# Adding expert outputs to the accumulators: tokens by columns turned into columns by tokens

## The chip, the cores and the metric

The kernel runs on one core of a Trainium2 chip. The metric is the device time of one launch in microseconds. Engine names in the profile: PE is TensorE's products, PEld its loads of the stationary operand, DVE VectorE, ACT ScalarE, POOL GpSimd, SP SyncE (which here issues the weight transfers).

## The reference, cut to what matters

One step of a two-layer decoder (a gated linear attention layer, then a sparse attention layer) for 256 prompt tokens and 8 sample tokens that share all weights. Each layer ends in a mixture of experts, and this is the part that matters here:

```python
def moe_ffn(h, ...):                     # x: 264 tokens x 1024
    s = jax.nn.sigmoid(x @ w_router)     # 64 experts, 8 chosen for a token
    ...
    y = routed_experts(x, eidx, wsel, w_gate, w_up, w_down) + swiglu(x, ws_gate, ws_up, ws_down)

def routed_experts(...):
    def body(y, inp):
        e, toks, wr = inp
        out = swiglu(x[toks], w_gate[e], w_up[e], w_down[e]) * wr[:, None]
        return y.at[toks].add(out), None

xp = xp + gt2p[:, None, :] * moe_ffn(...)     # prompt tokens, one gate vector
xs = xs + gt2s[:, None, :] * moe_ffn(...)     # sample tokens, a gate vector each
```

D_MODEL is 1024, EXPERT_FF 256, everything is float32. The next layer's norm, or the final norm, follows.

## The kernel before

The activations are kept turned: xT holds 1024 columns as KT = 8 blocks of 128 partitions, with 264 tokens along the free axis. A layer's expert stage (pe_experts, and functions of the same name for the other engines) works through blocks of CAP = 64 tokens of one expert. Two such blocks make a pair, whose 128 gathered token rows lie in xg and, turned, in xgT. The 64 experts of a layer are 32 pairs; blocks of experts with more than 64 tokens form overflow pairs, whose number is read at run time. The main loop goes over 4 experts (u = 0 to 3) per iteration, with four ring slots of weights that SyncE fills, each refilled once the y signal of the expert that used it has come.

For one expert, pe_body does this on TensorE, in this order:
- gate and up product (L1205): the 64 tokens are the stationary operand, 256 columns of weights stream, 16 products in two column halves of the array; ScalarE takes the silu (L1468), VectorE multiplies to hm (L1409);
- meanwhile part of the add of the pair before (pe_add_pair);
- transpose of hm (L1216), ScalarE copies it to hTt (L1470);
- meanwhile, in the first expert of a pair, half of the turn of the next pair's rows (pe_turn_half, L1164), in the second the rest of the add;
- the down product (L1230), after which ScalarE copies y to ysb (L1478, L1479);
- in the first expert, the other half of the turn (L1164).

Adding a pair's output to the right tokens is a product too. OH (VectorE, L1413) has a row for each of the pair's 128 rows and a column for each of the 264 tokens: it holds the routing weight where the row belongs to the token, and zero elsewhere. ysb holds the pair's output, 128 rows of 1024 columns. pe_add makes OH the stationary operand and streams ysb: for each of two blocks of 128 tokens and each of two halves of 512 columns one product with 128 stationary columns (L1172, chunks 0 to 3), and for the eight sample tokens two products with eight stationary columns, which stand in different column groups of the array (L1176, chunk 4). The sums stay in five of the eight PSUM banks for the whole layer, tokens on partitions. Before the first pair, the shared expert's output shT is put there by products with the identity (L1266, L1267).

The sums are tokens by columns, but xT is columns by tokens. So after the last pair pe_combine, dve_combine and act_combine bring the sums to SBUF (L1444 on ScalarE, L1420 and L1422 on VectorE), turn them back (L1281, L1287, L1291), and VectorE adds them to xT with the gates (L1427, L1430, L1433, L1437). Each L1437 raises ffn_added, for which ScalarE waits before it squares a block of xT (L484); TensorE sums the squares for the next norm (L496).

ScalarE and VectorE also wait for the signal "added", which the last product of an add raises: VectorE before it writes the next OH over the same buffer, ScalarE before it writes ysb.

Of the kernel before, what the change touches and what calls it, by code (L numbers as in the profile page):

```python
# [153 lines left out]
def build(nc, ins, outs):  # L154
    ctx = ExitStack()
    with ctx:
# [839 lines left out]
        eid, npr = tk(NOV).bitcast(I32), tk(1).bitcast(I32)  # L996
        nprf = tk(1)
        mix8 = tk(KT, DEC)
        accS = xgT[0].rearrange("p k c -> p (k c)")[0:40, 0:512]
        wr = mrow[:, 0:KT * NE].rearrange("p (k e) -> p k e", k=KT)  # L1000
        rb = mrow[:, 512:512 + NE]

# [161 lines left out]
                ins_ = pe.transpose(PS[:, 6, k * P:(k + 1) * P], xv[:, 4 * half + k, :], K["ident"])  # L1164
            ins_.then_inc(M(l, "tx"), 1)

        def pe_add(par, parts):

            for c in parts:
                if c < 4:  # L1170
                    T, j = c // 2, c % 2
                    ins_ = pe.matmul(PS[:, c, :], OH[par][:, T * P:(T + 1) * P], ysb[par][:, 512 * j:512 * j + 512],  # L1172
                                     start=False, stop=True, skip_group_check=True)
                else:
                    for j in range(2):
                        ins_ = pe.matmul(PS[32 * j:32 * j + DEC, 4, :], OH[par][:, SEQ:TOK], ysb[par][:, 512 * j:512 * j + 512],  # L1176
                                         start=False, stop=True, skip_group_check=True)
            return ins_

        def pe_add_pair(l, m, par, parts):  # L1180

            if 0 in parts:
                wait_alone(pe, M(l, "ysb"), m * 2 + 2)
                pe.wait_ge(M(l, "oh"), m + 1)
            ins_ = pe_add(par, parts)
            if 4 in parts:
                ins_.then_inc(M(l, "added"), 1)

        def pe_body(l, i, n, h2, u, s, wsem, wval, over):

            b = u % 2
            par = 1 if over else u // 2
            last = None if isinstance(h2, int) and h2 == 0 else h2 - 1

            def add(*chunks):
                if last is not None:
                    pe_add_pair(l, last, 1 if over else 1 - par, chunks)
            if b == 0:
# [54 lines left out]
        def pe_experts(l):  # L1253
# [7 lines left out]
                    pe_body(l, i, n, h2, u, s, S(f"slot_loaded{s}"), i * 48 + 48 * first, over)  # L1261
            pe.wait_ge(S("sh_out"), PER["sh_out"] * l + KT)
            for k in range(KT):
                j, c = k // 4, slice(P * (k % 4), P * (k % 4) + P)
                for T in range(2):
                    pe.matmul(PS[:, 2 * T + j, c], shT[:, k, T * P:(T + 1) * P], K["ident"], start=(k % 4 == 0), stop=True, skip_group_check=True)  # L1266
                pe.matmul(PS[32 * j:32 * j + DEC, 4, c], shT[:, k, SEQ:TOK], K["ident"], start=(k % 4 == 0), stop=True, skip_group_check=True)  # L1267
# [6 lines left out]
            pe_add(1, (4,)).then_inc(S("acc"), 1)  # L1274
            pe_add(1, (0, 1)).then_inc(S("acc"), 1)
            pe_add(1, (2, 3)).then_inc(S("acc"), 1)

        def pe_combine(l):
            pe.wait_ge(S("acc_row0"), l + 1)
            for k in range(KT):  # L1280
                m = pe.transpose(PS[:, k // 4, P * (k % 4):P * (k % 4) + P], ysb[0][:, k * P:(k + 1) * P], K["ident"])  # L1281
                if k % 4 == 3:
                    m.then_inc(S("acc_T"), 1)
            pe.wait_ge(S("acc_row1"), 2 * l + 1)
            for k in range(KT):
                q = slice(32 * (k // 4), 32 * (k // 4) + DEC)
                m = pe.transpose(PS[:, 4 + 2 * (k // 4), DEC * (k % 4):DEC * (k % 4) + DEC], accS[q, P * (k % 4):P * (k % 4) + P], K["ident"][q, q])  # L1287
            m.then_inc(S("acc_T"), 1)
            pe.wait_ge(S("acc_row1"), 2 * l + 2)
            for k in range(KT):  # L1290
                m = pe.transpose(PS[:, 2 + k // 4, P * (k % 4):P * (k % 4) + P], ysb[1][:, k * P:(k + 1) * P], K["ident"])  # L1291
                if k % 4 == 3:
                    m.then_inc(S("acc_T"), 1)

        def dve_shared(l):

# [119 lines left out]
            dve.wait_ge(M(l, "gathered1"), n2 * 16 + (NE // 4 + 1) * 16)  # L1416

        def dve_combine(l):
            dve.wait_ge(S("acc"), 3 * l + 1)
            dve.tensor_copy(accS, PS[0:40, 4, :]).then_inc(S("acc_row1"), 1)  # L1420
            dve.wait_ge(S("acc"), 3 * l + 3)
            dve.tensor_copy(ysb[1].rearrange("p (b n) -> p b n", b=2), PS[:, 2:4, :]).then_inc(S("acc_row1"), 1)  # L1422
            turned = lambda T, k: PS[:, 2 * T + k // 4, P * (k % 4):P * (k % 4) + P]
            for k in range(KT):
                if k % 4 == 0:
                    dve.wait_ge(S("acc_T"), 5 * l + (k // 4 + 1))
                dve.scalar_tensor_tensor(out=xT[:, k, 0:P], in0=turned(0, k), scalar=modT2[:, l, 40 + k, 0:1], in1=xT[:, k, 0:P], op0=ALU.mult, op1=ALU.add)  # L1427
            dve.wait_ge(S("acc_T"), 5 * l + 3)
            for j in range(2):
                ins_ = dve.tensor_tensor(mix8[:, 4 * j:4 * j + 4, :], PS[:, 4 + 2 * j, 0:4 * DEC].rearrange("p (k t) -> p k t", t=DEC),  # L1430
                                         modT2[:, l, 40 + 4 * j:44 + 4 * j, 1:9], ALU.mult)
            dv(ins_)
            dve.tensor_tensor(xT[:, :, SEQ:TOK], xT[:, :, SEQ:TOK], mix8, ALU.add)  # L1433
            for k in range(KT):
                if k % 4 == 0:
                    dve.wait_ge(S("acc_T"), 5 * l + (k // 4 + 4))
                dve.scalar_tensor_tensor(out=xT[:, k, P:SEQ], in0=turned(1, k), scalar=modT2[:, l, 40 + k, 0:1],  # L1437
                                         in1=xT[:, k, P:SEQ], op0=ALU.mult, op1=ALU.add).then_inc(S("ffn_added"), 1)
            dve.wait_ge(S("ffn_added"), KT * (l + 1))
            dve.sem_inc(S("x_new"), 1)  # L1440

        def act_combine(l):
            act.wait_ge(S("acc"), 3 * l + 2)
            act.copy(ysb[0].rearrange("p (b n) -> p b n", b=2), PS[:, 0:2, :]).then_inc(S("acc_row0"), 1)  # L1444


        def act_route(l):
# [731 lines left out]
        def _(pe_):  # L2179
# [6 lines left out]
            pe_gla()  # L2186
            pe_route(0)
            pe_experts(0)
            pe_combine(0)
            pe_norm(2, norm_sq, 5)  # L2190
            pe_dsa()
            pe_route(1)
            pe_experts(1)
            pe_combine(1)
            pe_norm(4, norm_sq, 5)
            pe_final()

# [28 lines left out]
        def _(act_):  # L2226
# [5 lines left out]
            act_route(0)  # L2232
            act_ada(1)
            act_experts(0)
            act_combine(0)
# [5 lines left out]
            act_combine(1)  # L2241
            act_norm(4, norm_sq, 5)

        @block.gpsimd
# [45 lines left out]
```

## Time and profile before

| | us |
|---|---|
| median of 3 runs | 1975.85 (1974.13 to 1976.91) |
| the profiled execution, its own time | 1975.85 |
| its span, first to last instruction | 1974.0 |
| PE busy | 1769.8 (90%) |
| PEld busy | 1031.2 (52%) |
| ACT busy | 439.3 (22%) |
| DVE busy | 399.1 (20%) |
| bytes moved | 552.28 MB, mean 280 GB/s |

The page of the profile gives such totals, and slices of the span. The two expert stages lie at about 385 to 980 us and 1375 to 1950 us; the rest is the projections, the attentions and the routing. An f32 product appears as two matmul instructions with a weight load each (a "pass"), a transpose as one. The mean duration of a matmul is longer than the distance to the next, as they are pipelined; what a stretch costs is better read from the chain of work that ended last, whose pieces add up to the time.

### The profile page before, as it was taken

The numbers are of one execution on the slowest core, as the hardware profiler recorded it, in microseconds if no ns is written. First come the engines' busy times: TensorE is split into PE (matmuls) and PEld (weight loads), VectorE is DVE, ScalarE is ACT, GpSimd is POOL, SyncE is SP. The second block draws the span as 40 slices with busy tenths as digits, with TensorE's granted clock in tenths as the row PEclk, the third lists the DMA queues.
The fourth block names the chain that finished last, engine by engine and source line by source line (L and its number), as shares of the span: only waits on it lengthen the run. The fifth ranks groups of instructions, "written<-read, shape, count | busy, mean of one in ns | idle before, by whom it ended". The sixth has DMA issues, their size and how long they took to land.

```text
span 1974.0 us, 28166 instructions
## 1 busy us (share of the span) xinstructions
PE 1769.8 (90%) x11026; PEld 1031.2 (52%) x11026; DVE 399.1 (20%) x1207; ACT 439.3 (22%) x958; POOL 161.9 (8%) x229
## 2 busy tenths in 40 slices
PE   6998986899999999999869737868999999999997
PEld 4676574544444444444447525656544444444444
DVE  3123444200000000000134734256000000000003
ACT  2211011022222222222212113110222222222222
POOL 0002100000000000000103050000000000000000
PEclk9899777799999999999979857867999999999998
DMA  9846435979999999997552120061799999999980
GB/s 364 323 167 220 173 115 190 396 314 387 390 390 394 384 383 387 387 391 313 205 190 86 62 79 0 24 260 72 285 397 393 389 395 386 385 389 389 390 324 22
DMA packets 139024, 552.28 MB, mean 280 GB/s; under 512 B 19407, under 2 KB 36637, under 8 KB 104662
## 3 DMA queue, kind: packets, MB, share of 16 engines
q1 hardware_dynamic: 120562, 513.82, 66.7%
q0 software_dynamic: 15392, 34.66, 5.0%
q10 hardware_dynamic: 3012, 3.00, 0.5%
q8 instruction: 41, 0.67, 0.1%
q14 instruction: 17, 0.14, 0.0%
HBM read 562.74 MB, written 8.60 MB: 289 GB/s over the span
## 4 chain that ended last, share of the span: by engine, by line
PE 77%; DVE 6%; ACT 2%; issue 2%; another core or an unknown queue 1%; DMA 1%; ACTq 0%; SPq 0%; DVEq 0%; POOLq 0%; POOL 0%
PE PS L1205 24%; PE PS L1172 13%; PE PS L1230 13%; PE PS L1164 4%; PE PS L1176 3%; PE PS L757 3%; PE PS L436 2%; PE PS L1702 2%; PE PS L1706 1%; PE PS L1090 1%; PE PS L1074 1%; PE PS L1742 1%; PE PS L1216 1%; PE PS L1100 1%
## 5 line engine op out<-in xcount | busy, mean ns | idle before, releaser
L1205 PE MATMUL PS<-ring,arena 128*64 128x256 f32 x4288 | 490.6, 382 | 4.6 <-DMA ring<-in_moe_w_down 3.0
L1205 PEld LDWEIGHTS PS<-ring,arena 128*64 128x64 f32 x4288 | 304.3, 137 | 185.9 <-issue 43.3
L1172 PE MATMUL PS<-arena 128*128 128x512 f32 x536 | 264.8, 617 | 0.0
L1230 PE MATMUL PS<-ring,arena 128*64 128x512 f32 x1072 | 259.6, 605 | 0.7 <-ACT arena L1470 0.7
L1409 DVE TENSOR_TENSOR arena<-arena,PS 128x128 f32<-128x128 f32 x134 | 38.5, 288 | 1066.2 <-ACT arena L1468 1066.2
L1172 PEld LDWEIGHTS PS<-arena 128*128 128x128 f32 x536 | 90.9, 189 | 116.5 <-issue 116.5
L1230 PEld LDWEIGHTS PS<-ring,arena 128*64 128x64 f32 x1072 | 65.0, 136 | 141.5 <-issue 79.1
L1478 ACT COPY arena<-PS 64x512 f32<-64x512 f32 x134 | 77.4, 578 | 266.6 <-PE PS L1230 266.6
L1496 POOL COPY arena<-arena 128x1 int32 (+1 forms) x71 | 13.0, 183 | 1385.6 <-PE PS L1164 1030.5
L1164 PEld LDWEIGHTS PS<-cst,arena 128*128 128x128 f32 x552 | 71.8, 192 | 74.6 <-issue 72.7
L1468 ACT ACTIVATE arena<-PS 128x128 f32<-128x128 f32 x134 | 37.1, 277 | 322.1 <-PE PS L1205 322.1
L1164 PE MATMUL PS<-cst,arena 128*128 128x128 f32 x552 | 91.2, 288 | 1.4 <-ACT arena L1485 1.4
L1485 ACT COPY arena<-PS 128x512 f32<-128x512 f32 x138 | 80.8, 586 | 49.0 <-PE PS L1164 47.3
L604 PE MATMUL PS<-hT,ring 128*128 128x264 f32 x384 | 88.5, 388 | 0.3 <-DVE modT L472 0.3
L1470 ACT COPY arena<-PS 128x128 f32<-128x128 f32 x134 | 35.5, 265 | 225.7 <-PE PS L1216 225.7
L604 PEld LDWEIGHTS PS<-hT,ring 128*128 128x128 f32 x384 | 72.0, 190 | 14.6 <-issue 2.5
L1479 ACT COPY arena<-PS 64x512 f32<-64x512 f32 x134 | 77.9, 581 | 1.6
L1498 POOL DMA_INDIRECT arena<-h_rows,arena x71 | 72.2, 1017 | 61.5 <-POOL arena L1496 60.3
L1176 PE MATMUL PS<-arena 128*8 128x512 f32 x268 | 69.1, 594 | 3.1 <-ACT arena L1485 3.1
L436 PE MATMUL PS<-ring,cT 128*32 128x256 f32 x768 | 67.5, 522 | 1.7 <-DMA ring<-in_w_ada 1.0
L757 PE MATMUL PS<-shT,ring 128*128 128x264 f32 x256 | 62.2, 401 | 0.9 <-DVE shT L2055 0.6
L757 PEld LDWEIGHTS PS<-shT,ring 128*128 128x128 f32 x256 | 50.4, 198 | 11.1 <-DVE shT L2055 1.0
(461 smaller groups left out, 1463.7 us busy)
## 6 DMA issues: line engine op xcount, KB each, us to landing
ring<-in_moe_w_gate SPq DMA_DIRECT2D x134, 1024.0 KB, 4.9
ring<-in_moe_w_up SPq DMA_DIRECT2D x134, 1024.0 KB, 6.9
ring<-in_moe_w_down SPq DMA_DIRECT2D x134, 1024.0 KB, 9.1
ring<-in_w_ada SPq DMA_DIRECT2D x32, 1152.0 KB
ring<-in_w_ada SPq DMA_DIRECT2D x16, 768.0 KB
ring<-in_gla_w_in SPq DMA_DIRECT2D x8, 1152.0 KB
ring<-in_dsa_w_in SPq DMA_DIRECT2D x6, 1024.0 KB
arena<-in_state_gla POOLq DMA_DIRECT2D x8, 512.0 KB, 5.9
```

Source lines behind the costliest of these rows:

```text
L436: m = pe.matmul(PS[32 * g:32 * g + 32, b + t // 2, 256 * (t % 2):256 * (t % 2) + 256], cT[:, 2 * g + kk, :], wide(s)[:, 2 * g + kk, 256 * ...
L604: m = pe.matmul(PS[:, b, 0:TOK], w8_[:, k, (m_ % 6) * P:(m_ % 6 + 1) * P], hT[:, k, 0:TOK], start=(k == 0), stop=(k == KT - 1))
L757: m = pe.matmul(PS[:, 4 + k % 4, 0:TOK], w3[:, kk, (k % 2) * P:(k % 2 + 1) * P], src[:, kk, :], start=(kk == 0), stop=(kk == KT - 1))
L1164: ins_ = pe.transpose(PS[:, 6, k * P:(k + 1) * P], xv[:, 4 * half + k, :], K["ident"])
L1172: ins_ = pe.matmul(PS[:, c, :], OH[par][:, T * P:(T + 1) * P], ysb[par][:, 512 * j:512 * j + 512], start=False, stop=True, skip_group_chec ...
L1176: ins_ = pe.matmul(PS[32 * j:32 * j + DEC, 4, :], OH[par][:, SEQ:TOK], ysb[par][:, 512 * j:512 * j + 512], start=False, stop=True, skip_gr ...
L1205: m = pe.matmul(PS[64 * half:64 * half + 64, 5, 0:256].rearrange("p (g n) -> p g n", g=2), rows[:, k, CAP * b:CAP * b + CAP], gu[:, :, k, ...
L1230: m = pe.matmul(PS[64 * j:64 * j + 64, 7, :], hTt[b][:, kk * CAP:(kk + 1) * CAP], ring[:, s, 2, kk * D + 512 * j:kk * D + 512 * j + 512], ...
L1478: act.copy(ysb[par][q, 0:512], PS[0:CAP, 7, :])
L1479: act.copy(ysb[par][q, 512:D], PS[CAP:P, 7, :]).then_inc(M(l, "ysb"), 1)
L1485: act.copy(xgT[into][:, 4 * half:4 * half + 4, :].rearrange("p k c -> p (k c)"), bank(6)).then_inc(M(l, "xgT"), 1)
L1498: pool.indirect_dma_start(out=xg[into], out_offset=None, in_=hrow_d[l], in_offset=IndirectOffsetOnAxis(ap=gi[:, into:into + 1], axis=0), b ...
```

## The change

The roles of the two operands of the add are swapped. ysb, 128 columns at a time, is now the stationary operand, and OH streams: 256 prompt tokens in one product and eight sample tokens in another, for each k of eight. The sums come out as columns by tokens, as xT has them: banks 0 to 3 hold the prompt's (two k to a bank), bank 4 the sample's. The start from shT is written the same way, with the identity as the stationary operand. pe_combine and act_combine go, accS too; dve_combine reads the accumulators directly, the sample first, then eight additions of 256 columns, each of which raises ffn_added. There is one signal acc per layer instead of three.

The eight k of an add are spread over the two experts of the next pair in another way: k 0 and 1 after the first expert's gate and up product, 2 and 3 after the second half turn at its end, 4 and 5 after the second expert's gate and up product, 6 and 7 after its transpose. In an overflow pair 0 to 3 and 4 to 7 stand in the first expert.

```diff
-        def pe_add(par, parts):
-            for c in parts:
-                if c < 4:
-                    T, j = c // 2, c % 2
-                    ins_ = pe.matmul(PS[:, c, :], OH[par][:, T * P:(T + 1) * P], ysb[par][:, 512 * j:512 * j + 512],
-                                     start=False, stop=True, skip_group_check=True)
-                else:
-                    for j in range(2):
-                        ins_ = pe.matmul(PS[32 * j:32 * j + DEC, 4, :], OH[par][:, SEQ:TOK], ysb[par][:, 512 * j:512 * j + 512],
-                                         start=False, stop=True, skip_group_check=True)
-        def pe_add_pair(l, m, par, parts):
+        def pe_add_pair(l, m, par, chunks):
...
+            for k in chunks:
+                rows = ysb[par][:, k * P:(k + 1) * P]
+                pe.matmul(PS[:, k // 2, 256 * (k % 2):256 * (k % 2) + SEQ], rows, OH[par][:, 0:SEQ], start=False, stop=True, skip_group_check=True)
+                ins_ = pe.matmul(PS[:, 4, DEC * k:DEC * k + DEC], rows, OH[par][:, SEQ:TOK], start=False, stop=True, skip_group_check=True)
+            if KT - 1 in chunks:
                 ins_.then_inc(M(l, "added"), 1)
...
             if over:
                 if b == 0:
-                    add(0, 1)
+                    add(0, 1, 2, 3)
             elif b == 0:
                 add(0, 1)
             else:
-                add(2, 3)
+                add(4, 5)
...
             if over and b == 0:
-                add(2, 3, 4)
+                add(4, 5, 6, 7)
...
             else:
-                add(4)
+                add(6, 7)
...
             elif not over and b == 0:
                 pe_turn_half(l, h2 + 1, 1 - par, i + par, 1)
+                add(2, 3)
...
             for k in range(KT):
-                j, c = k // 4, slice(P * (k % 4), P * (k % 4) + P)
-                for T in range(2):
-                    pe.matmul(PS[:, 2 * T + j, c], shT[:, k, T * P:(T + 1) * P], K["ident"], start=(k % 4 == 0), ...)
-                pe.matmul(PS[32 * j:32 * j + DEC, 4, c], shT[:, k, SEQ:TOK], K["ident"], start=(k % 4 == 0), ...)
+                pe.matmul(PS[:, k // 2, 256 * (k % 2):256 * (k % 2) + SEQ], K["ident"], shT[:, k, 0:SEQ], start=(k % 2 == 0), ...)
+                pe.matmul(PS[:, 4, DEC * k:DEC * k + DEC], K["ident"], shT[:, k, SEQ:TOK], start=(k == 0), ...)
...
         def dve_combine(l):
...
+            dve.wait_ge(S("acc"), l + 1)
+            dv(dve.tensor_tensor(mix8, PS[:, 4, 0:KT * DEC].rearrange("p (k t) -> p k t", k=KT), modT2[:, l, 40:48, 1:9], ALU.mult))
+            dv(dve.tensor_tensor(xT[:, :, SEQ:TOK], xT[:, :, SEQ:TOK], mix8, ALU.add))
             for k in range(KT):
+                dve.scalar_tensor_tensor(out=xT[:, k, 0:SEQ], in0=PS[:, k // 2, 256 * (k % 2):256 * (k % 2) + SEQ], scalar=modT2[:, l, 40 + k, 0:1],
+                                         in1=xT[:, k, 0:SEQ], op0=ALU.mult, op1=ALU.add).then_inc(S("ffn_added"), 1)
```

What this does to the order on TensorE is shown at two places. In these rows a product counts once, whatever its passes; the names are output, then streamed and stationary operand (arena holds xgT, ysb, OH, hm and hTt), and the numbers are the output's. First a place in the loop of layer 0, from the down product of a pair's first expert to the add after the second expert's gate and up product, before:

```order
L1230 MATMUL PS<-ring,arena 64x512 x4
L1161 ISA
L1164 MATMUL PS<-cst,arena 128x128 x4
L1205 MATMUL PS<-ring,arena 64x256 x16
L1172 MATMUL PS<-arena 128x512 x2
```

And the same stretch in the changed kernel (L1219 is the down product, L1163 the turn, L1194 the gate and up product):

```order
L1219 MATMUL PS<-ring,arena 64x512 x4
L1160 ISA
L1163 MATMUL PS<-cst,arena 128x128 x4
L1173 MATMUL PS<-arena 128x256
L1174 MATMUL PS<-arena 128x8
L1173 MATMUL PS<-arena 128x256
L1174 MATMUL PS<-arena 128x8
L1194 MATMUL PS<-ring,arena 64x256 x16
L1173 MATMUL PS<-arena 128x256
L1174 MATMUL PS<-arena 128x8
L1173 MATMUL PS<-arena 128x256
L1174 MATMUL PS<-arena 128x8
```

Two k of the add (L1173 and L1174 each twice) now stand between the half turn and the gate and up product, and two more take the place of the two products of 512 columns.

The second place follows at once: the add after the second expert's gate and up product, its transpose, the rest of the add and its down product, before:

```order
L1172 MATMUL PS<-arena 128x512 x2
L1215 REGISTER_ALU
L1216 MATMUL PS<-cst,arena 128x128
L1176 MATMUL PS<-arena 8x512 x2
L1230 MATMUL PS<-ring,arena 64x512 x4
```

And in the changed kernel:

```order
L1173 MATMUL PS<-arena 128x256
L1174 MATMUL PS<-arena 128x8
L1173 MATMUL PS<-arena 128x256
L1174 MATMUL PS<-arena 128x8
L1204 REGISTER_ALU
L1205 MATMUL PS<-cst,arena 128x128
L1173 MATMUL PS<-arena 128x256
L1174 MATMUL PS<-arena 128x8
L1173 MATMUL PS<-arena 128x256
L1174 MATMUL PS<-arena 128x8
L1219 MATMUL PS<-ring,arena 64x512 x4
```

The two products with eight stationary columns (L1176) have become two k, each a product of 256 and one of eight streamed columns, and with that eight loads of 128 stationary columns. The start from shT changes alike: three products per k (two with 128 and one with eight rows of output, 128 columns streamed in each) are now one of 256 and one of eight streamed columns.

## Rows read from the trace of the kernel before

**Rows 1.** The page's head: span and instructions.
```profile
span 1974.0 us, 28166 instructions
```

**Rows 2.** Table by stretches: busy us (instructions), granted clock, DMA share, GB/s.
```profile
450.00:900.00 450.00, 450.00 (x2714) 219.91 (x2713) 26.79 (x81) 122.22 (x268) 32.24 (x54) 1.00 0.99 389
```

**Rows 3.** Chain of work, one expert pair: start us, us, engine, tile, line.
```profile
500.50 1.92 PE PS L1172 x4
502.42 0.11 PE PS L1216
502.52 0.44 PE PS L1164 x4
502.96 1.87 PE PS L1230 x8
504.83 0.64 PE PS L1164 x4
505.47 3.60 PE PS L1205 x32
509.07 1.91 PE PS L1172 x4
510.99 0.11 PE PS L1216
511.10 0.96 PE PS L1176 x4
512.06 1.87 PE PS L1230 x8
513.93 3.45 PE PS L1205 x32
```

**Rows 4.** Groups by shape: count | busy us, mean ns | idle before.
```profile
L1172 PE MATMUL PS<-arena 128*128 128x512 f32 x536 | 264.8, 617 | 0.0
```

**Rows 5.** Chain of work in the second layer's attention.
```profile
1240.98 0.43 PE PS L1856 x2
1241.41 0.12 PE PS L1857 x2
1241.53 0.54 PE PS L1856 x2
```

**Rows 6.** Table by stretches, three microseconds of that attention.
```profile
1241.00:1244.00 3.00, 3.00 (x20) 2.73 (x20) 0.00 (x0) 0.58 (x1) 0.00 (x0) 1.00 0.00 0
```

**Rows 7.** Timeline of the weight loads, start of the program.
```profile
34.33 1.41 PEld L447 LDWEIGHTS PS<-cst,mrow 128*128 128x128 f32 x12 [1.63 <-ACT mrow L467]
```

**Rows 8.** Timeline of TensorE, first expert of layer 0, where no add stands.
```profile
402.41 0.33 PE L1216 MATMUL PS<-cst,arena 128*128 128x128 f32 x1 [0.69 <-DVE arena L1409]
```

**Rows 9.** Chain of work at the end of layer 0's experts.
```profile
977.40 6.46 DMA arena<-h_rows,arena
...
989.00 6.74 PE PS L496 x16
```

**Rows 10.** Chain of work at the end of layer 1's experts.
```profile
1944.65 1.03 PE PS L1176 x4
...
1952.64 0.21 DVE arena L1430 x2
...
1953.10 0.27 DVE xT L1437
...
1953.87 5.53 PE PS L496 x16
```

**Rows 11.** Groups by shape, VectorE: one gated addition of 256 columns.
```profile
L532 DVE SCALAR_TENSOR_TENSOR xT<-PS,modT,xT 128x256 f32<-128x256 f32 x16 | 7.7, 484 | 53.6 <-PE PS L757 53.6
```

**Rows 12.** Chain of work at the head of layer 1's experts.
```profile
1374.29 1.22 PE PS L1266 x4
1375.51 0.53 PE PS L1267 x2
...
1384.74 0.66 PE PS L1164 x4
```

More of the change, by code:

```diff
@@ L998, in build @@
         mix8 = tk(KT, DEC)
-        accS = xgT[0].rearrange("p k c -> p (k c)")[0:40, 0:512]
         wr = mrow[:, 0:KT * NE].rearrange("p (k e) -> p k e", k=KT)
@@ L1165, in pe_turn_half @@
             ins_.then_inc(M(l, "tx"), 1)
-        def pe_add(par, parts):
-            for c in parts:
-                if c < 4:
-                    T, j = c // 2, c % 2
-                    ins_ = pe.matmul(PS[:, c, :], OH[par][:, T * P:(T + 1) * P], ysb[par][:, 512 * j:512 * j + 512],
-                                     start=False, stop=True, skip_group_check=True)
-                else:
-                    for j in range(2):
-                        ins_ = pe.matmul(PS[32 * j:32 * j + DEC, 4, :], OH[par][:, SEQ:TOK], ysb[par][:, 512 * j:512 * j + 512],
-                                         start=False, stop=True, skip_group_check=True)
-            return ins_
-        def pe_add_pair(l, m, par, parts):
-            if 0 in parts:
+        def pe_add_pair(l, m, par, chunks):
+            if 0 in chunks:
                 wait_alone(pe, M(l, "ysb"), m * 2 + 2)
                 pe.wait_ge(M(l, "oh"), m + 1)
-            ins_ = pe_add(par, parts)
-            if 4 in parts:
+            for k in chunks:
[3 more added lines that the diff above has]
+            if KT - 1 in chunks:
                 ins_.then_inc(M(l, "added"), 1)
@@ L1263, in pe_experts @@
             for k in range(KT):
-                j, c = k // 4, slice(P * (k % 4), P * (k % 4) + P)
-                for T in range(2):
-                    pe.matmul(PS[:, 2 * T + j, c], shT[:, k, T * P:(T + 1) * P], K["ident"], start=(k % 4 == 0), stop=True, skip_group_check=True)
-                pe.matmul(PS[32 * j:32 * j + DEC, 4, c], shT[:, k, SEQ:TOK], K["ident"], start=(k % 4 == 0), stop=True, skip_group_check=True)
+                pe.matmul(PS[:, k // 2, 256 * (k % 2):256 * (k % 2) + SEQ], K["ident"], shT[:, k, 0:SEQ], start=(k % 2 == 0), stop=True, skip_group_check=True)
+                pe.matmul(PS[:, 4, DEC * k:DEC * k + DEC], K["ident"], shT[:, k, SEQ:TOK], start=(k == 0), stop=True, skip_group_check=True)
             pe_turn_half(l, 0, 0, 0, 0)
@@ L1273, in pe_experts @@
             pe.wait_ge(M(l, "oh"), n2 + NE // 2)
[L1274 to L1279, printed above, removed]
-            for k in range(KT):
[L1281 to L1293, printed above, removed]
+            for k in range(KT):
+                rows = ysb[1][:, k * P:(k + 1) * P]
+                pe.matmul(PS[:, k // 2, 256 * (k % 2):256 * (k % 2) + SEQ], rows, OH[1][:, 0:SEQ], start=False, stop=True, skip_group_check=True)
+                m = pe.matmul(PS[:, 4, DEC * k:DEC * k + DEC], rows, OH[1][:, SEQ:TOK], start=False, stop=True, skip_group_check=True)
+            m.then_inc(S("acc"), 1)
         def dve_shared(l):
@@ L1418, in dve_combine @@
         def dve_combine(l):
[L1419 to L1423, printed above, removed]
-            for k in range(KT):
[L1425 to L1438, printed above, removed]
+            dve.wait_ge(S("acc"), l + 1)
+            dv(dve.tensor_tensor(mix8, PS[:, 4, 0:KT * DEC].rearrange("p (k t) -> p k t", k=KT), modT2[:, l, 40:48, 1:9], ALU.mult))
+            dv(dve.tensor_tensor(xT[:, :, SEQ:TOK], xT[:, :, SEQ:TOK], mix8, ALU.add))
+            for k in range(KT):
+                dve.scalar_tensor_tensor(out=xT[:, k, 0:SEQ], in0=PS[:, k // 2, 256 * (k % 2):256 * (k % 2) + SEQ], scalar=modT2[:, l, 40 + k, 0:1],
+                                         in1=xT[:, k, 0:SEQ], op0=ALU.mult, op1=ALU.add).then_inc(S("ffn_added"), 1)
             dve.wait_ge(S("ffn_added"), KT * (l + 1))
             dve.sem_inc(S("x_new"), 1)
-        def act_combine(l):
-            act.wait_ge(S("acc"), 3 * l + 2)
-            act.copy(ysb[0].rearrange("p (b n) -> p b n", b=2), PS[:, 0:2, :]).then_inc(S("acc_row0"), 1)
         def act_route(l):
@@ L2188, in _ @@
             pe_experts(0)
-            pe_combine(0)
             pe_norm(2, norm_sq, 5)
@@ L2193, in _ @@
             pe_experts(1)
-            pe_combine(1)
             pe_norm(4, norm_sq, 5)
@@ L2234, in _ @@
             act_experts(0)
-            act_combine(0)
             act_norm(2, norm_sq, 5)
@@ L2240, in _ @@
             act_experts(1)
-            act_combine(1)
             act_norm(4, norm_sq, 5)
```

## The prediction

> **What bounds the kernel now.** I read the page first for the span, 1974.0 us [rows 1]; the launch's own time was 1975.85 us, so 1.85 us lie around the span, and 1975.85 is also the median of the three timed runs. The second view is the table by stretches. In the middle of the first expert loop the matmul engine is busy for all of 450 us at full clock, its granted 1.00, while VectorE and ScalarE work 27 and 122 us of it. The DMA engines are busy too, 0.99 of the time at 389 GB/s [rows 2]. The reader is to see two limits close together there, and must ask which ends last. That is answered by the third view, the chain of work that ended last, over one pair of experts: every piece of it is TensorE, from 500.50 to 517.38, 16.88 us, with no wait between the pieces [rows 3]. So the weights are always there in time, TensorE's own instruction stream sets the pace, and a microsecond more or less in a pair appears in the span, except that a large gain would run into the DMA soon. The last thing to see is the number of pairs: L1172 has 536 passes, eight to a pair, so 67 pairs over both layers [rows 4]. Two of these adds are the last ones of a layer and stand outside the loops, so 65 are inside.
>
> **The change in the loop.** An f32 product shows in the trace as two passes, each with a load of the stationary operand in front. What the old add costs per pair is in the chain: two pieces of L1172 at 1.91 us, and L1176 at 0.96 us [rows 3], 4.78 us. In each 1.91 are four passes of 512 columns. How much is the passes and how much the entry from the half-width products of L1205? The two-pass product with half as many columns, 256, takes 0.43 us in a steady stream (the piece at 1240.98) [rows 5]; so a pass of 512 takes 0.43, four take 1.71, and 0.20 is entry.
>
> The new add has the same columns for the prompt: eight products of 256 columns, 8 x 0.43 = 3.42 us, against 4 x 0.85 = 3.42 before. Nothing is won or lost on that part. The sample part is where the change costs. Before, the eight tokens were the stationary operand (8 columns to load) and 512 columns of ysb streamed past, for 0.96 us. Now ysb's 128 columns are the stationary operand, and only eight columns stream past it; it is loaded anew for each of 16 passes. The trace has that shape: in the attention of the second layer L1856 streams 256 columns and L1857 one column past the same 128x128 stationary operand, and both load it again. There the chain gives 0.12 us for the passes of L1857 and 0.54 for those of L1856 after them, 0.66 us together [rows 5] and the pattern repeats up to 1244, at granted clock 1.00 [rows 6]. So the small product costs 0.66 - 0.43 = 0.23 us, about twice the 0.11 us in which one load of 128 columns follows the next (12 loads of L447 in 1.41 us, with 9 columns streamed between them [rows 7]). That is the reason I give it: a long product hides the next load behind itself, a product of one, eight or nine columns hides nothing. Eight columns instead of one change no load, and I take 0.66.
>
> The Trainium skill, "TensorE: Matmul & The Clock Gate", section "LDWEIGHTS (loading the stationary operand)", states the same and speaks against the change: the time of a load goes with the columns of the stationary operand, and not with its rows or with what is streamed afterwards. By its formula 128 columns give an estimate of 107 ns; the trace agrees with 0.11 us.
>
> By positions in the pair, a segment being two of the eight k, 2 x 0.66 = 1.31 us:
> - after the gate and up product of each expert: 0.20 entry + 1.31 = 1.51 instead of 1.91, twice, -0.80;
> - after the second half turn of the first expert (L1164, 0.64 before L1205 follows): a segment that was not there, +1.31;
> - after the transpose of the second expert: 1.31 and up to 0.11 for the first load instead of 0.96, so +0.35 to +0.46. I take +0.37.
> Sum +0.88 us per pair. Over 65 pairs, +57.2 us; the overflow bodies have all eight k in one body and come to the same sum.
>
> What could be hidden or uncovered there: the 0.40 us shorter segment after L1205 is cover for the path through ScalarE and VectorE to hm. Where nothing covers it, TensorE waits 0.69 us for hm [rows 8]; 1.51 us cover it still. The path to hT is covered by the half turn as before, and by the longer segment in the second expert. "added" still fires ahead of the down product of the second expert, so neither ScalarE's copies to ysb nor VectorE's OH get it later within a pair. The queue of SyncE only sees its y signals 5% further apart, so the DMA gets slack and brings no new wait.
>
> Bounds of the pair: if the entries in front of segments went away as well, the sum would be 1.31 x 4 - 4.58 = +0.66; if each load took more, as the 1.41 us of twelve allow with the last one's end counted in (0.12 each), plus a fresh entry of 0.1 after each small group, +1.1. That is +43 to +71 us.
>
> **The change outside the loop.** After the last expert of a layer: before, TensorE's last adds started at 1944.65, then came copies, transposes and sixteen additions, and the next norm's products (L496) started at 1953.87 [rows 10]. Now the eight k take 0.1 + 8 x 0.66 = 5.35 us and end at 1950.0; VectorE starts 0.2 later; the sample's instructions took 0.46 us (1952.64 to 1953.10), and from the first addition to L496 it was 0.77 us [rows 10]. The first addition is now 256 columns wide, 0.48 us as in L532 [rows 11], some 0.2 more, so L496 starts at 1950.2 + 0.46 + 0.97 = 1951.6, 2.2 us earlier. In the first layer VectorE's start hangs on a transfer, the last gather, which runs from 977.40 for 6.46 us, to 983.87 [rows 9]. The last adds would be done before that, so VectorE starts at 983.9, and L496 at 985.4 instead of 989.00, 3.6 us earlier. Together -5.8 us. The norm itself takes 5.53 and 6.74 us at a clock that had fallen (eight products of 264 columns at the full one would be 8 x 0.44 = 3.5). With a shorter idle time ahead of it the clock may stay up: that makes the far end -11 us, of which I count nothing.
>
> At the head of a layer, the shared expert's result is put in the accumulators: 10.45 us (1374.29 to 1384.74) for eight k of three products with 128 columns each, and the first k takes 1.75 us, since the clock is low at first [rows 12]. Now it is 256 and 8 columns: 10.45 x 2/3 = 7.0, and eight small products of at least 0.23, 1.8, so 8.8 us, -1.7 us in each layer, -3.4 together (bounds: -5, when the low clock ends early enough, and 0, when the loads are slower at the low clock by as much as the streams are).
>
> Sum: 1974.0 + 57.2 - 5.8 - 3.4 = 2022.0, and with 1.85 around it 2023.9. I write 2023. Low end 1974 + 43 - 11 - 5 + 1.85 = 2003; high end 1974 + 71 - 5 + 0 + 1.85 = 2042.
>
> **The rivals.** (1) The small product is nearly free, and the kernel gets faster. Mechanism: the second load of ysb, or both, is drawn ahead behind the 256 columns, as all others are. Then the pair's adds are 4 segments of 0.86, plus 0.2 entry twice and 0.1 once, 3.9 us, against 4.78: -0.9 us per pair, 16.0 us. The DMA would cut that: 0.99 busy at 389 GB/s leaves a few per cent at most [rows 2]; say -0.7 kept, -45 - 9 + 1975.85 = about 1922 us. The sign turns where a small product costs under some 0.12 us (0.88 / 8 less than 0.23). Against it: rows 5 have just this pattern, and one small product costs 0.23 in each of its repetitions, with nothing waited for. For it: only that L1857 streams one column, and L1173's neighbours differ.
> The Trainium skill, same page, sections "Wait — 56ns, not 53.3ns?" and "Step-by-step: what each phase is for", says that loads are pulled ahead of running products into a background buffer, and that products start no closer than about 25 ns however small they are; an estimate from it alone is 2 x 25 = 50 ns for the small product, on this rival's side. The trace's 0.23 us does not agree with it, because a load cannot hide behind a stream of a few nanoseconds.
> (2) The gain at the ends decides: the adds cost the same as before (+0.0 to +0.1 per pair), and only the -9 us of the ends remain, about 1967 to 1974. This needs a small product of 0.12 us, which no row with a 128-column f32 load shows.
> (3) Slower by more: the low clock. If the loops' many short products let the granted clock fall, each 16.88 us pair would stretch by microseconds, and the time would pass 2050. Against it: rows 6, 1.00 in a stretch made of nothing but this pattern.
>
> **How the numbers follow.** The forecast 0.89; rival 1 0.05; rival 2 0.02; rival 3 0.04. The range for 8 in 10 is 2005 to 2038, the bounds of the unit costs a little cut. About 0.2%, 4 us, is what a measurement of this kernel can tell from no change. Faster by over that: rival 1 and half of rival 2, 0.06. Within it 0.01 to 0.02. Slower 0.92.
>
> **What would show it.** In the new chain over a pair in the loop: the 256-column pieces at 0.54 and the eight-column pieces at 0.12, four segments of 1.3 us, the pair at 17.7 to 17.8 us instead of 16.88, all of it TensorE; DMA below 0.95 busy in the loop and clock 1.00. At the layer's end, L496's successor 2 to 4 us after VectorE's first sample instruction, and no copies or transposes; at the head 9 us for the accumulators' start. It would be wrong if the eight-column rows stood closer than 0.1 us to their neighbours, if a wait for ACT or DMA came into the pair's chain, or if the clock in the loop were below 1.00.

## The result, and the profile after

The changed kernel took 2010.31 us at the median of four runs (2007.05 to 2012.34), against 1976.38 us of the kernel before in the same series. The ratio is 1.0166, with a 95% interval of 1.0141 to 1.0192: slower by 34 us. Measured once more, on another occasion, it was 2003.99 against 1974.31 us, 1.0160 (1.0131 to 1.0189): slower by 30 us. The profiled execution of the first series was one of its short ones: 2000.2 us, with a span of 1998.3, 24.3 more than in [rows 1]. The first experiment comes back to that difference between executions.

The table by stretches of the changed kernel, for the stretch of [rows 2] (columns as there), shows the same limit as before:

```profile
450.00:900.00 450.00, 450.00 (x3155) 298.47 (x3154) 25.12 (x77) 118.01 (x258) 31.06 (x52) 1.00 0.95 376
```

TensorE is busy for all of the 450 us at granted clock 1.00. The weight loads (second busy figure) went from 220 to 298 us, and the DMA's rate fell from 389 to 376 GB/s. The pair takes longer, and the loads of the stationary operand are what grew.

The page's groups (count, busy us, mean ns) say where they are: L1173 streams the prompt's 256 columns, L1174 the sample's eight.

```profile
L1173 PE MATMUL PS<-arena 128*128 128x256 f32 x1040 | 338.9, 413 | 0.0
...
L1174 PEld LDWEIGHTS PS<-arena 128*128 128x128 f32 x1040 | 197.6, 190 | 26.8
L1173 PEld LDWEIGHTS PS<-arena 128*128 128x128 f32 x1040 | 159.4, 193 | 48.9 <-issue 48.9
L1174 PE MATMUL PS<-arena 128*128 128x8 f32 x1040 | 147.9, 214 | 0.0
```

There are as many passes of eight columns as of 256, 1040 each in the loops (65 pairs x 8 k x 2 passes), and each has its own load of 128 columns. The mean of 190 ns is longer than the distance from one load to the next, since they overlap.

The chain of work over one pair (columns as in [rows 3], from one first expert's down product to the next) is the place to read the cost:

```profile
500.51 1.87 PE PS L1219 x8
502.38 0.64 PE PS L1163 x4
503.02 0.43 PE PS L1173 x2
503.45 0.12 PE PS L1174 x2
503.57 0.53 PE PS L1173 x2
504.11 0.12 PE PS L1174 x2
504.23 3.60 PE PS L1194 x32
507.83 0.63 PE PS L1173 x2
508.46 0.12 PE PS L1174 x2
508.58 0.53 PE PS L1173 x2
509.12 0.12 PE PS L1174 x2
509.24 0.16 PE PS L1205
...
517.95 1.87 PE PS L1219 x8
```

From 500.51 to 517.95 it is 17.44 us, against 16.88 in [rows 3], +0.56 us. The pieces are the four segments of the add: 1.41 us after each L1194 (0.63 + 0.12 + 0.53 + 0.12) and 1.21 us at the two other places (0.43 + 0.12 + 0.53 + 0.12), 5.24 us together, against 4.78 in [rows 3]. The transpose of hm (L1205) has 0.16 instead of 0.11, twice; it now follows a small product, and in the kernel without these (below) it has 0.11 again. The rhythm 0.43 or 0.53, then 0.12, is that of [rows 5].

65 pairs x 0.56 = 36.4 us. The rest of the span's difference is found by the stages. An expert stage runs here from the first product of a layer's fill of the accumulators to the first of the next norm (L496):

| stage of the profiled executions, us | before | after | difference |
|---|---|---|---|
| experts of layer 0 | 603.94 | 612.71 | +8.8, of which 33 pairs +18.5 |
| from that norm to layer 1's fill | 385.29 | 382.52 | -2.8 |
| experts of layer 1 | 579.58 | 597.81 | +18.2, of which 32 pairs +17.9 |
| last norm and output | 20.13 | 20.10 | 0.0 |

Beside the pairs, 9.7 us were given back in layer 0 and nothing on balance in layer 1 in this execution. In layer 0 the head has 4.9 of it (first down product 13.18 us after the fill's start, before 18.07) and the end 2.9. Most of the other 1.9 stands at an overflow pair at the layer's end, ahead of which TensorE waits for weights in both kernels (3.03 us before, 2.63 after). Its first gate and up product took 5.36 us before, partly at the lower clock (0.56 on the mean from 957 to 960 us), and 3.67 after. Of the -2.8 in the middle, 1.2 are the norm's products, 5.53 us long instead of the 6.74 of [rows 9]. At the end of layer 1 the chain is the short one that the code promises, answering to [rows 10]:

```profile
1971.17 0.69 PE PS L1264 x2
1971.87 0.12 PE PS L1265 x2
...
1976.45 0.13 PE PS L1265 x2
...
1976.69 0.24 DVE arena L1393
...
1976.95 0.24 DVE xT L1394
...
1977.21 0.49 DVE xT L1396
...
1977.73 0.43 ACT arena L484
...
1978.20 5.53 PE PS L496 x16
```

From the start of the last adds to L496 it is 7.03 us, against 9.22 in [rows 10]: 2.2 us less, as worked out. The head of layer 1, though, eats this up. There the fill is as long as before, answering to [rows 12]:

```profile
1380.39 1.22 PE PS L1254 x2
1381.61 0.23 PE PS L1255 x2
...
1390.80 0.96 PE PS L1163 x4
...
1394.30 5.51 PE PS L1194 x32
```

The fill takes 10.41 us to 1390.80, and the first expert's gate and up product takes 5.51 us, where it took 3.69 before. The first down product stands 20.81 us after the fill's start, before 18.33: the head of layer 1 costs 2.5 us more than before. The table by stretches gives the reason, the granted clock. First come ten microseconds of the changed kernel, all at the lower level; then the 26 us from the fill's start, first in the kernel before and then in the changed one:

```profile
1380.00:1390.00 10.00, 9.61 (x30) 8.26 (x31) 0.33 (x3) 0.00 (x0) 2.44 (x4) 0.50 0.15 41
...
1374.00:1400.00 26.00, 22.70 (x138) 14.22 (x138) 1.14 (x5) 4.45 (x10) 4.83 (x8) 0.87 0.24 79
...
1380.00:1406.00 26.00, 23.48 (x111) 16.76 (x113) 0.95 (x5) 4.04 (x8) 4.83 (x8) 0.65 0.13 35
```

The clock's mean was 0.87 there before and 0.65 after. The low stretch ended about 6 us after the fill's start before, and about 18 us after it now.

### The profile page after: what moved, and what is told of

Its sections match the earlier page's. It is cut to its first block, busy times and chain, and to the rows that moved or that the text cites. A ratio compares the mean times of both kernels' runs of the same rounds, so it can differ in the third digit from the quotient of the medians.

```text
span 1998.3 us, 30662 instructions
## 1 busy us (share of the span) xinstructions
PE 1794.7 (90%) x12286; PEld 1245.9 (62%) x12286; DVE 393.8 (20%) x1185; ACT 438.3 (22%) x956; POOL 162.3 (8%) x229
## 4 chain that ended last, share of the span: by engine, by line
PE 78%; DVE 6%; issue 3%; ACT 2%; another core or an unknown queue 1%; DMA 0%; ACTq 0%; SPq 0%; DVEq 0%
PE PS L1194 24%; PE PS L1173 14%; PE PS L1219 12%; PE PS L1163 4%; PE PS L1174 3%; PE PS L757 3%; PE PS L436 2%; PE PS L1657 2%; PE PS L1661 1%; PE PS L1205 1%; PE PS L1089 1%; PE PS L1073 1%; PE PS L1697 1%; PE PS L1099 1%
## 5 line engine op out<-in xcount | busy, mean ns | idle before, releaser
L1194 PE MATMUL PS<-ring,arena 128*64 128x256 f32 x4288 | 490.7, 382 | 4.2 <-DMA ring<-in_moe_w_down 2.6
L1194 PEld LDWEIGHTS PS<-ring,arena 128*64 128x64 f32 x4288 | 304.0, 137 | 179.9 <-issue 44.4
L1173 PE MATMUL PS<-arena 128*128 128x256 f32 x1040 | 338.9, 413 | 0.0
L1219 PE MATMUL PS<-ring,arena 128*64 128x512 f32 x1072 | 259.6, 605 | 0.7 <-ACT arena L1425 0.7
L1174 PEld LDWEIGHTS PS<-arena 128*128 128x128 f32 x1040 | 197.6, 190 | 26.8
L1173 PEld LDWEIGHTS PS<-arena 128*128 128x128 f32 x1040 | 159.4, 193 | 48.9 <-issue 48.9
L1174 PE MATMUL PS<-arena 128*128 128x8 f32 x1040 | 147.9, 214 | 0.0
L1219 PEld LDWEIGHTS PS<-ring,arena 128*64 128x64 f32 x1072 | 65.0, 136 | 87.1 <-issue 76.5
L1163 PEld LDWEIGHTS PS<-cst,arena 128*128 128x128 f32 x552 | 73.0, 194 | 56.4 <-issue 54.4
L1163 PE MATMUL PS<-cst,arena 128*128 128x128 f32 x552 | 92.6, 291 | 1.4 <-ACT arena L1440 1.4
```

What stands on the lines that cost most here:

```text
L1173: pe.matmul(PS[:, k // 2, 256 * (k % 2):256 * (k % 2) + SEQ], rows, OH[par][:, 0:SEQ], start=False, stop=True, skip_group_check=True)
L1174: ins_ = pe.matmul(PS[:, 4, DEC * k:DEC * k + DEC], rows, OH[par][:, SEQ:TOK], start=False, stop=True, skip_group_check=True)
```

## Experiments

The open questions were these. Is a small product's price its exposed loads (theory A)? Why was the pair's +0.88 too much? What do the ends give, and what does the clock take back (theory B)? And can the sample's sums be had at less cost?

**The changed kernel again.**

> The changed kernel once more, for a second profiled execution. Theory A (loads): the pair in the loop is 17.44 us again, within 0.02, in any execution, since it is TensorE's own stream at full clock. Theory B (clock): what differs between the profiled execution (2000.2 us) and the timed median (2010.3) is the granted clock at the head of a layer's experts (385 to 400 us and 1380 to 1400 us) and in the stages with gaps; a second trace should show another time for those pieces (5.4 us in layer 0 and 10.4 us in layer 1 in the first trace) and the loop unchanged. If instead the pair's time differs, B falls and something in the loop varies. Median expected 2006 to 2012 us.

Measured: 2003.99 us at the median, 1998.88 to 2011.82; 1.0160 (1.0131 to 1.0189). The pair is 17.44 us again. From the fill's first product to the first of the turn behind it, the head of layer 0 took 6.93 us, where the first trace had 5.27, as three of its eight k ran wholly or partly at the lower clock; in layer 1 it took 10.26 in both. Stage by stage the loops agree within 0.1 us (599.53 and 599.47 us from the first down product to the norm in layer 0). So in these two the loops do not vary, and the clock at the heads does. Both are short executions, though (spans of 1998.3 and 1997.0 us), and no trace of a long one was had. What speaks for the clock there too: over sixteen executions of the first series, those of 2000 us had a mean granted clock of 0.927 to 0.930, those of 2010 to 2015 us one of 0.917 to 0.923. And the trace of the next kernel, whose fill is the same, shows a slower head of layer 0: the clock was low there for 19 us, and the first down product stands 21.61 us after the fill's start, not 13.18. That the whole spread of 13 us is of this kind is an inference.

**Without the small products.** The loops' L1174 is left out, so the sample tokens get no more than the last pair's share of the routed experts' output:

```diff
                 pe.matmul(PS[:, k // 2, ...], rows, OH[par][:, 0:SEQ], ...)
-                ins_ = pe.matmul(PS[:, 4, DEC * k:DEC * k + DEC], rows, OH[par][:, SEQ:TOK], ...)
```

> Leaves out, in the loops, the eight-column products of the add (the routed experts' part of the sample tokens); the last add of a layer keeps them. Theory A (a small product hides no load): each costs 0.22 to 0.23 us, so the pair falls from 17.44 by 1.8 to 15.6 us of TensorE work, but the weights' transfer (389 GB/s at 16.88 us a pair, already 0.99 busy) cannot follow below about 16.2 us; waits for DMA come into TensorE's chain and the median is about 2010 - 65 x 1.25 = 1929 us, range 1915 to 1940. Rival (the small product costs only the 0.12 us of its own piece): pair 16.5 us, no wait for DMA, median about 1949.

Measured: 1910.17 us, ratio 0.9659 (0.9630 to 0.9689). The chain over the same pair:

```profile
502.28 1.87 PE PS L1218 x8
...
504.79 0.87 PE PS L1173 x4
505.66 3.60 PE PS L1193 x32
509.26 1.06 PE PS L1173 x4
...
518.24 1.86 PE PS L1218 x7
```

From 502.28 to 518.24 it is 15.96 us, 1.48 less than with them, so 0.185 us for a small product on the mean, between the two theories. The segments show how it comes: 0.87 instead of 1.21, and 1.06 instead of 1.41, so 0.34 to 0.35 for two small products and not 0.46. Inside a segment a small product costs 0.12 and lengthens the next piece by 0.11; the last one of a segment costs 0.12, and nothing more where half-width products (L1219, L1194) follow: their pieces are 1.87 and 3.60 in both kernels, with or without a small product ahead. It costs 0.05 more where the transpose follows. The other half of my expectation was wrong as well: the DMA did follow. It ran at 411 GB/s and 1.01 busy, and TensorE waited for nothing in this stretch:

```profile
450.00:900.00 450.00, 450.00 (x2999) 266.41 (x2994) 27.98 (x85) 129.07 (x282) 33.50 (x56) 1.00 1.01 411
```

**Each small product twice.**

```diff
                 ins_ = pe.matmul(PS[:, 4, DEC * k:DEC * k + DEC], rows, OH[par][:, SEQ:TOK], ...)
+                ins_ = pe.matmul(PS[:, 4, DEC * k:DEC * k + DEC], rows, OH[par][:, SEQ:TOK], ...)
```

> Does each eight-column product of the add in the loops twice (the sample's sums get it twice). Theory A: each added one costs two exposed loads, 0.21 to 0.23 us: 8 x 65 x 0.22 = +114 us, about 2124 us, and the pair is 19.2 us. Rival (0.12 us each, the issue of the instructions alone): +62 us, about 2072 us. A full load hides nowhere between two small products, so in the chain two pieces of small passes should stand for 0.12 + 0.21 us.

Measured: 2126.31 us, ratio 1.0776 (1.0748 to 1.0804). The added line is L1175:

```profile
502.75 0.63 PE PS L1173 x2
503.37 0.12 PE PS L1174 x2
503.50 0.22 PE PS L1175 x2
503.72 0.53 PE PS L1173 x2
```

Each added product has a piece of 0.22 us, two loads of 0.11, and the pair is 19.22 us (506.42 to 525.64, from a second expert's down product to the next pair's). Theory A holds and the rival, 0.12 us, is excluded: a small product between others costs its two loads in full.

**Three segments instead of four.**

```diff
             elif b == 0:
-                add(0, 1)
+                add(0, 1, 2, 3)
...
                 pe_turn_half(l, h2 + 1, 1 - par, i + par, 1)
-                add(2, 3)
```

> The changed kernel with k 2 and 3 of the add moved from behind the second half turn to directly behind k 0 and 1 (three segments per pair instead of four). The prediction added an entry for every segment; the trace shows that a segment ahead of the half-width products of L1194 costs 1.21 us and lets these keep their 3.60. Theory A with that reading: in the chain the moved segment costs 0.53 + 0.12 + 0.53 + 0.12 = 1.31 instead of 1.21, +0.1 us a pair, +6 us. If each segment cost an entry of its own, as the prediction had it, the move would save 0.1 to 0.2 us a pair, -6 to -13 us.

Measured: 2008.56 us, 1.0182 (1.0155 to 1.0210); the interval overlaps with those of the changed kernel, so the median settles nothing. The chain does. A pair is 17.54 us (501.88 to 519.42), +0.10, and in it the merged segment follows on 0.63 + 0.12 + 0.53 + 0.12 with 0.53 + 0.12 + 0.53 + 0.12 (the pieces of 256 columns are shown):

```profile
516.09 0.63 PE PS L1173 x2
...
516.84 0.53 PE PS L1173 x2
...
517.50 0.53 PE PS L1173 x2
...
518.15 0.53 PE PS L1173 x2
```

A segment of its own ahead of half-width products is not dearer than one merged, but cheaper. So there is no entry that every segment pays. What the prediction did pay too much in each segment is the last small product: it stood there at 0.23 us and has 0.12. The entry of 0.20 after the gate and up product is real: the first piece there has 0.63, and 0.43 behind the turn or the transpose.

**The ends and the prompt's part alone.** The sample's sums are done as before the change, in the fill too, and turned at the end; all else is the changed kernel. The k of the prompt stand 0 to 3 and 4 to 7 after the two gate and up products, and add(KT), after the second expert's transpose, is the sample's:

```diff
+        def pe_add_samples(par):
+            for j in range(2):
+                ins_ = pe.matmul(PS[32 * j:32 * j + DEC, 4, 0:512], OH[par][:, SEQ:TOK], ysb[par][:, 512 * j:512 * j + 512], ...)
...
-                add(0, 1)
+                add(0, 1, 2, 3)
-                add(4, 5)
+                add(4, 5, 6, 7)
-                add(6, 7)
+                add(KT)
-                add(2, 3)
```

> Keeps the prompt's products and the ends of the change, and does the sample's sums as before the change did: eight tokens stationary, two column groups of 512 columns, turned at the end by eight small transposes. So in the loop only the shape of the prompt's products differs from the kernel before, at the same sum of streamed columns. Theory A: the pair costs 16.88 us, as before the change, and what is left against before is the ends alone: 2 to 4 us at the end of each layer, up to 3 at the head of layer 0, so 1966 to 1971 us. If swapping the prompt's operands cost something of its own (more loads per streamed column), the pair would be above 16.9 and the time above 1975.

Measured: 1972.05 us over twelve runs, ratio 0.9981 (0.9969 to 0.9992), 3 us less than before at the medians. In its chain the eight passes of 256 columns have 1.92 us, as the four of 512 in [rows 3], and the sample's piece 0.96:

```profile
509.52 1.92 PE PS L1181 x8
511.45 0.11 PE PS L1213
511.56 0.96 PE PS L1170 x4
512.52 1.87 PE PS L1227 x8
```

The pair is 16.90 us (500.94 to 517.84), 0.02 more than in [rows 3]. So swapping the prompt's operands costs next to nothing, and what is left for this kernel's ends is small, 3 us at the median.

These are not quite the ends of the change, though. The fill still has the sample's products of before, and the first down products stand 17.96 and 17.48 us after its start, where the kernel before has 18.07 and 18.33 and the changed one 13.18 and 20.81. What the change's own ends gave can be estimated from the medians: +34 and +30 us in all, with 36.4 from the loops, leave 2 to 7 us saved beside the loops.

**Four column groups for the sample.**

```diff
-            for j in range(2):
-                ins_ = pe.matmul(PS[32 * j:32 * j + DEC, 4, 0:512], OH[par][:, SEQ:TOK], ysb[par][:, 512 * j:512 * j + 512], ...)
+            for j in range(4):
+                ins_ = pe.matmul(PS[32 * j:32 * j + DEC, 4, 0:256], OH[par][:, SEQ:TOK], ysb[par][:, 256 * j:256 * j + 256], ...)
```

The k of the prompt stand 0 to 3 and 4 to 6 after the two gate and up products, and 7 with the sample after the second transpose.

> Keeps the prompt's products of the change (ysb stationary, 256 columns streamed, sums as columns by tokens, read directly at the end), and does the sample's as before the change, with the eight tokens stationary, but in four column groups of 256 columns each; the sample's sums are turned at the end by eight small transposes. Theory A: the sample part costs 0.43 us for the streams plus 0.1 for the entry instead of 16 exposed loads; the pair is 16.88 - 0.43 = 16.45 us, 65 x 0.43 = 28 us less than before in the loops and some 5 us less at the ends: about 1943 us. If four column groups do not run side by side (0.85 us as two groups do), 1971 us. If the prompt's products with 256 columns cost more than those with 512 for the same sum of columns, it shows here too, as more than 0.43 us for the two passes of a k.

Measured: 1943.99 us, ratio 0.9838 (0.9815 to 0.9862). The pair is 16.49 us (501.55 to 518.04), and the sample's eight passes in four column groups have 0.55 us:

```profile
509.26 0.43 PE PS L1181 x2
509.70 0.55 PE PS L1170 x8
510.25 1.87 PE PS L1227 x8
```

This version beats both kernels, by 30 us the one before.

**TensorE kept at work ahead of layer 1's head.** In the changed kernel and in the last one:

```diff
                 m.then_inc(S("sel_used"), 1)
+                if l == 1 and i >= 3:
+                    for _ in range(3):
+                        pe.matmul(PS[:, 0, 0:256], K["ident"], cst[:, 0:256], start=True, stop=True)
```

> The changed kernel with three more products of 256 columns, whose result nobody reads, after each of the last four groups of list products (L1146) in layer 1's routing, where TensorE otherwise stands idle for 2.3 to 2.7 us waiting for VectorE. Theory B (the low clock at the head of layer 1's experts is what eats part of the gain of the ends): with TensorE at work before it, the fill takes 5.3 us instead of 10.26 and the first down product comes 13.2 us after the fill's start instead of 20.4 to 20.8, about 7 us less; 2000 to 2004 us at the median. Rival (the clock stays low there whatever runs before it, or the products delay the lists by as much): no difference.

Measured: 2001.17 us, 1.0138 (1.0109 to 1.0168), which overlaps with the 1.0160 (1.0131 to 1.0189) without it. The trace is clear for the head: the fill takes 5.26 us instead of 10.26, and the first down product stands 13.2 us after the fill's start instead of 20.4 and 20.8. But 3.3 us came back at the end of the layer, where in this execution most of the last adds ran at the lower clock, with pieces of 1.05 and 0.23 instead of 0.53 and 0.12:

```profile
1971.49 1.05 PE PS L1267 x2
1972.55 0.23 PE PS L1268 x2
```

> hybrid4 with the same additional products in layer 1's routing. Theory B: fill of layer 1 at 7.5 us instead of 10.39 and first down product at 15.5 us instead of 20.03, so 4 to 5 us less than hybrid4: about 1939 us. Rival: 1944 us, as hybrid4.

Measured: 1940.06 us, 0.9825 (0.9804 to 0.9846). In the trace the fill of layer 1 is 7.56 us instead of 10.39, and the first down product comes at 15.50 instead of 20.03. The medians differ in the direction of theory B in both pairs of kernels, by 2.8 us (from after_again) and by 3.9, but the intervals overlap in both. The effect on the head is shown; a gain of the whole is not.

## Why the prediction was right or wrong, point by point

- **What bounds the kernel.** Right for the pairs: TensorE's stream, without waits, at full clock, and the DMA close behind. Right too that no wait for ScalarE or VectorE took its place. The DMA was to fall below 0.95 busy in the loop; it had 0.95.
- **The price of a small product.** The mechanism was right for a small product among others: with 128 stationary columns and eight streamed, nothing hides the loads. The row of the attention gave 0.66 us for a k, and the segments have it (0.53 + 0.12). The doubled product measured 0.22, and 0.23 had been taken.
- **The sum per pair, +0.88.** This is the step that was off most: +0.56 was measured. It was mis-sized in "By positions in the pair". Every k was priced at 0.66, the last one of a segment too, so each small product paid for two loads. But 0.66 as a period holds the load of the next k. The last small product of a segment has only its 0.12, and the half-width products behind it take no longer for it: 1.87 and 3.60 us with and without one ahead. The segments came out at 1.41, 1.21, 1.41 and 1.21 instead of 1.51, 1.31, 1.51 and 1.33, 0.42 less together, and the transposes 0.10 more. Over 65 pairs that is 21 us too much.
- **The bounds of the pair.** The low end, +0.66, was too high as well, and by a slip: it subtracts 4.58 us for the old add, whose pieces in [rows 3] come to 4.78. With that it is 5.24 - 4.78 = +0.46, and 5.24 is what the four segments measured. The low end of the time would then have been 13 us lower.
- **The ends, -9.2.** At the end of layer 1, -2.2 was right. At the end of layer 0, from the last adds' start to L496, it was 8.44 us instead of 11.33, -2.9 instead of -3.6: VectorE did wait for the gather, as said, but that landed 7.2 us after its issue instead of 6.46. The heads, -1.7 each, were wrong in both directions: -4.9 in layer 0, where the clock was up at once in this trace (over six traces with this fill the first down product there came after 13.2 to 21.6 us), and +2.5 in layer 1, where it stayed low for 17 to 18 us from the fill's start instead of 6. The fill itself gained nothing there (10.41 us against 10.45), which the prediction had as its bound; that the low stretch could become longer was in no term or bound. By the medians all of this came to 2 to 7 us saved, not 9.
- **The time.** 2023 us was forecast. The first median, 2010.31, is 13 us below it and inside the range of 2005 to 2038; the second, 2003.99, is a little under its low end. That the first came so near is partly luck: the loops' cost was put 21 us too high and the gain of the ends, by that median, 7 us too high, and the two errors work against each other.
- **The rivals.** Rival 1, nearly free, falls by the doubled product. Rival 2, adds as dear as before, falls by the chain; hybrid2 comes nearest to that case, and gave 1972, in its 1967 to 1974. Rival 3, the low clock in the loops, did not come: 1.00 from 450 to 900 us. The low clock did matter, but at the heads, where I had not put it as a cost.
- **The DMA as a floor.** "A few per cent at most" was about right, but the leaning on it was not: without the small products the pair fell by 1.48 us to 15.96 and the DMA delivered all of it, at 411 GB/s against 389.

## What to carry to other kernels

A period read from a repeating pattern holds the load of its successor; a segment that ends in something else must not be charged with it again, so price a new group by its pieces and check what its neighbour's piece already holds. When an operand with few columns can go on either side of a product, try it as the stationary one with the long one streaming, in several column groups: here eight products with 16 exposed loads, 1.48 us a pair, became one piece of 0.55 us. Layout changes that save a turn at the end of a stage are worth what is measured there, 2 to 7 us in all here, against anything inside a loop of 65 pairs. And look at the granted clock where a stage starts, in the new kernel too: a fill that takes 5.3 us at full clock took 10.3 here at the lower level, no less than the old one.

## What the runs showed of the hardware that was not expected

- The loads of the stationary operand slow down with the granted clock. At clock 0.50 a k of the fill took 1.05 + 0.23 us, at 1.00 it took 0.53 + 0.12: all of it doubled, the small product's part included. The Trainium skill, "TensorE: Matmul & The Clock Gate", section "LDWEIGHTS (loading the stationary operand)", states about P/1.2 ns for P columns. At clock 1.00 the traces agree (0.11 us for 128). At 0.50 they do not: an estimate from the pieces, 1.28 less 0.85 for the streams (twice the 0.43 at full clock), leaves 0.43 us for a small product, or 0.21 per load, and the measurement decides.
- The DMA engines, at 0.99 busy and 389 GB/s in [rows 2], gave 411 GB/s at 1.01 when TensorE asked for more. A share near 1 was not yet the limit.
- Four column groups of eight stationary columns ran side by side with 256 streamed columns each: 0.55 us, against 0.96 for two groups with 512. The Trainium skill, "TensorEngine Tiling (Array Packing)", section "Key Properties", says that tiles work independently; the trace agrees, four times the 0.43 us of one would be 1.71.
- Where the clock was low when a layer's fill began, it stayed low longer with the new fill. That holds for the six such heads with it (layer 1 of the changed kernel in both traces, of place3 and of double_small, and both layers of no_small): about 11 to 19 us after the fill's start, with TensorE at work on the fill, the turns and the first expert. In the six heads with three products per k (both layers of the kernel before and of hybrid2, layer 1 of hybrid4, layer 0 of hybrid4_warm) it was 4.5 to 6.5 us. In two more heads with the new fill (layer 0 of after_again and of place3) the clock fell only 0.8 us after the start and was back at 4.2. So the longer low stretch goes with the new fill; why is not shown. Three products of 256 columns in each of the gaps of 2.3 to 2.7 us ahead of layer 1's head took the low stretch away in both kernels tried; in the kernel before this was not tried.
